# The final output's twelve stores: six move from SyncE's queue to GpSimd's

## The chip, the cores and the metric

The program runs on one core of a Trainium2 chip. The core has a matrix engine (PE, TensorE), three engines for elementwise work (DVE is VectorE, ACT is ScalarE, POOL is GpSimd), and SP (SyncE), which computes nothing and issues DMAs. A DMA is issued on the queue of an engine and carried out by the core's 16 DMA engines, which all queues share. The metric is the device time of one execution in microseconds; the median of three runs of the kernel before is 3333.95 us (3333.06 to 3337.2).

## The reference, cut to what matters

One inference step of a two-layer decoder for 256 prompt tokens and 64 sample tokens (8 sequences of 8), model width 2048. Layer 0 mixes tokens by retention, layer 1 by a pooling mixer; each is followed by a SwiGLU network of width 5632, with conditioned norms in front and gates behind. At the end stands one norm, and its result is the output that the change stores:

```
x = x + g2[:, None] * swiglu(h, ffn_w_in[i], ffn_w_out[i])      # last sub-layer of layer 1
return rmsnorm(x, final_norm_g), ...                             # y_prompt [1,256,2048], y_sample [8,8,2048]
```

All is float32, so the two y outputs are 320 rows of 8 KB, 2.62 MB in all. The states of the two mixers are outputs too; GpSimd's queue stores them long before the end.

## The kernel before, in words

The activations stay on chip, transposed: channels lie on partitions, 16 chunks of 128, and all 320 tokens lie side by side in a row. Weights stream in 512 KB blocks from HBM on SP's queue (`load`, L358); ACT and DVE split each block into two parts (L652, L963), and PE multiplies three products of parts with the tokens (`products`, L1493). Each engine runs its own program in written order, and semaphores with constant counts tie the programs together. Nothing plans the order at run time.

The last stage, around which the change lies, is this. When the last residual strips are done, ACT multiplies the 16 chunks by the final gain (`times_gain`, L687) and PE turns them back into token order, 128 columns at a time (`turn_out`, L2004 and L1472). The result falls into twelve tiles in PSUM: n = 3q + t, with q the quarter of 512 columns and t the token group (0 and 1 are the two prompt groups of 128 rows, 2 is the 64 sample rows). In between, PE sums the squares (L1573), DVE makes a variance of them (`factor_of_tokens`, L1002), and POOL raises it to the power of minus a half (`inverse_root`, L523). With this factor, DVE scales the six even tiles into SBUF (L1461) and counts up `y_staged[0]`; ACT scales the six odd tiles (`copy_out`, L681) and counts up `y_staged[1]`. The twelve results stand in twelve places, so nothing has to be stored before the next may be written. PE waits for the same counts before it writes over a tile of PSUM.

SP issues all twelve stores, in the order of n (L502 to L508), each after the count of its tile, and then waits for all of them (L509). A prompt tile is 128 rows of 2 KB (256 KB), a sample tile 64 rows of 2 KB (128 KB). POOL's last instruction is the power of minus a half (L620, by L523), and its queue carried its last DMAs in the pooling mixer. DMAs of POOL's queue are the states' loads and stores: `load_state` (L535), the sample state's store (`send`, L579: 1 MB each, in pieces of 2 KB) and the pool history (L610, L613: 30 KB each).

Of the kernel before, what the change touches and what calls it, by code (L numbers as in the profile page):

```python
# [34 lines left out]
P = 128  # L35
# [3 lines left out]
NS, TS = 8, 8  # L39
# [138 lines left out]
def decoder_step(nc, a, o):  # L178

    with ExitStack() as ctx:  # L180
# [3 lines left out]
        def sem(name):  # L184
            return ctx.enter_context(nc.semaphore(name))
# [3 lines left out]
        with ExitStack() as under:  # L189
# [61 lines left out]
        out_rows = ([big[:, 5120 + 512 * s:5632 + 512 * s] for s in range(6)]  # L251
                    + [f[:, 512 * s:512 * s + 512] for s in range(2) for f in
                       (vT[:, :, :].rearrange("p c t -> p (c t)"), v_s[:, :, :, :].rearrange("p c b t -> p (c b t)"),
                        v_tok[:, :, :].rearrange("p c t -> p (c t)"))])
# [72 lines left out]
        mix_in, m_pool, m_smp, n_sum = sem("mix_in"), sem("m_pool"), sem("m_smp"), sem("n_sum")  # L327
        m_f32, m_hi, m_lo = sem("m_f32"), sem("m_hi"), sem("m_lo")
        y_scaled, y_turned, y_staged = sem("y_scaled"), sem("y_turned"), [sem("y_staged0"), sem("y_staged1")]
        y_out = sem("y_out")  # L330


        strips = np.cumsum([8, H * 14, FF_STEPS * 12, 2 + 8, FF_STEPS * 12])
# [5 lines left out]

        def block_of(w, row, col):  # L340
            return w[bass.ds(row, 512), bass.ds(col, BN)].rearrange("(k p) c -> p k c", p=P)

        block = ctx.enter_context(nc.Block())

# [2 lines left out]
        def _(sp):  # L347
# [35 lines left out]
            def load_k16(w, cols, ada=False):  # L383
                for n in range(8):
                    load_block(block_of(w, 512 * (n % 4), cols[n // 4]), ada)

            def load_k4(w, row):
                for s in range(8):
                    load_block(block_of(w, row, BN * s))
# [24 lines left out]
            def load_first(g):  # L414

                j, k = FIRST[g]
                load_block(block_of(w_in, 512 * k, (VCOL, VCOL + BN, KCOL)[j]))
# [81 lines left out]
            load_k4(a["ffn_w_out"][1], (FF_STEPS - 1) * 512)  # L499


            for q in range(4):  # L502
                for t, rows in enumerate((P, P, NS * TS)):
                    n = 3 * q + t
                    dst = (o["y_prompt"][0, P * t:P * t + P, :] if t < 2 else
                           o["y_sample"].rearrange("b t d -> (b t) d"))[:, 512 * q:512 * q + 512]
                    sp.wait_ge(y_staged[n % 2], n // 2 + 1)
                    sp.dma_start(dst, out_rows[n][0:rows, :]).then_inc(y_out, 16)  # L508
            sp.wait_ge(y_out, 16 * 12)  # L509


        @block.gpsimd
        def _(pool):
# [7 lines left out]
            def inverse_root(src, dst, have, need, ready):  # L521
                pool.wait_ge(have, need)
                nc.gpsimd.tensor_tensor(dst, src, minus_half[:, 0:src.shape[1]], ALU.pow).then_inc(ready, 1)  # L523
# [15 lines left out]
            def add_squares(n, s):  # L539

                pool.wait_ge(n_sq, 8 * n - 4 + s + 1)
                if s > 1:
                    pool.wait_ge(n_part, PARTS[n] + s - 1)
                other = squares[n][0] if s == 1 else y[:, :, :]
                nc.gpsimd.tensor_tensor(y[:, :, :], other, squares[n][s % 2], ALU.add).then_inc(n_part, 1)  # L545
# [60 lines left out]
            for q in range(4):  # L606
# [4 lines left out]
                for b in range(NS):  # L611
                    rows = slice(USW * (b % 4) + TS, USW * (b % 4) + USW)
# [5 lines left out]
            for s in range(1, 7):  # L618
                add_squares(4, s)
            inverse_root(var[:, 0:3], rstd[:, 0:3], n_var, 5, n_rstd)  # L620


        @block.scalar
# [1422 lines left out]
```

## Time and profile before

| what | value |
|---|---|
| median of three runs | 3333.95 us (3333.06 to 3337.2) |
| profiled execution, and its span | 3339.98 us, 3338.2 us |
| PE busy | 3263.1 us (98%) |
| DVE, ACT, POOL busy | 51%, 32%, 4% |
| SP's queue (q1 hardware_dynamic) | 619.27 MB, 55.0% of the 16 engines |
| POOL's queue (q0 software_dynamic) | 75.02 MB, 7.0% |
| chain that ended last | PE 93%, DVE 3%, DMA 3% |

The profile's page gives one execution. The busy share of an engine counts only the time in which it computes; issuing a DMA is listed apart, under the engine's name with a q (SPq). A DMA share of 1.00 means that the 16 DMA engines had packets under way all the time; GB/s beside it says how much they moved. The span begins with the first and ends with the last recorded work, and the execution's own time is 1.8 us longer here.

### The profile page before, as it was taken

How to read it: one execution, taken by the hardware profiler on the slowest of the kernel's cores; microseconds unless marked ns; L12 is line 12 of the kernel's file. 1: busy time of each engine (PE TensorE's matmuls, PEld its weight loads, DVE VectorE, ACT ScalarE, POOL GpSimd, SP SyncE). 2: the span in 40 equal slices, each digit the busy share in tenths (PEclk: the TensorE clock that was granted, in tenths of full speed). 3: DMA queues.
4: the chain of work that ended last, by engine and by line, in shares of the span. 5: the costliest groups of instructions: out<-in, count | busy, mean ns of one | idle time of the engine just before them, and what ended most of it. 6: DMA issues, size and time to landing. Idle time of an engine off the chain costs nothing.

```text
span 3338.2 us, 54638 instructions
## 1 busy us (share of the span) xinstructions
PE 3263.1 (98%) x23675; PEld 3064.6 (92%) x23675; DVE 1706.9 (51%) x2656; ACT 1071.8 (32%) x1272; POOL 125.9 (4%) x168
## 2 busy tenths in 40 slices
PE   7999999999999989999999999998999999999999
PEld 5798898988999868999999999998899999999998
DVE  3336464554746665444444444446745555555555
ACT  2232323323233223233333323225333333333334
POOL 0000000000000010000000000002000000000001
PEclk8999999999999999999999999998899999999999
DMA  9966867768657576777667776663344444444443
GB/s 341 360 225 198 276 209 252 248 214 276 215 180 223 205 269 232 249 245 251 241 232 253 244 254 237 237 227 104 98 148 152 151 147 151 152 148 149 152 150 109
DMA packets 508338, 701.17 MB, mean 210 GB/s; under 512 B 22429, under 2 KB 428382, under 8 KB 507769
## 3 DMA queue, kind: packets, MB, share of 16 engines
q1 hardware_dynamic: 486464, 619.27, 55.0%
q0 software_dynamic: 20544, 75.02, 7.0%
q8 instruction: 187, 3.06, 0.4%
q10 hardware_dynamic: 1090, 3.39, 0.3%
q14 instruction: 53, 0.43, 0.0%
HBM read 656.11 MB, written 41.48 MB: 209 GB/s over the span
## 4 chain that ended last, share of the span: by engine, by line
PE 93%; DVE 3%; DMA 3%; ACT 1%; issue 0%; POOL 0%; ACTq 0%; SPq 0%; DVEq 0%; POOLq 0%
PE pair L1493 81%; PE adab L1506 4%; PE m L1472 1%; PE m L1765 1%; DMA sb_raw<-in_ada_w 1%; DMA sb_h_under<-in_ada_w 1%; PE m L1729 1%; PE adab L1611 1%; DVE sb_big L1292 1%; DVE sb_w_lo L963 0%; PE pair L1472 0%; PE m L1971 0%; PE m L1791 0%; PE m L1709 0%; DMA sb_raw<-in_ret_w_in 0%
## 5 line engine op out<-in xcount | busy, mean ns | idle before, releaser
L963 DVE TENSOR_TENSOR sb_w_lo<-sb_raw,sb_w_hi 128x1024 fp32r<-128x1024 f32 x792 | 966.4, 1223 | 1149.1 <-ACT sb_w_hi L652 1143.0
L652 ACT ACTIVATE sb_w_hi<-sb_raw 128x1024 fp32r<-128x1024 f32 x792 | 838.5, 1061 | 1864.5 <-PE pair L1493 1630.6
L1493 PE MATMUL pair<-sb_h_hi,sb_w_hi 128*128 128x320 f32 x4448 | 1035.3, 314 | 16.4 <-DVE sb_h_lo L1058 7.4
L1493 PE MATMUL pair<-sb_h_lo,sb_w_hi 128*128 128x320 f32 x4448 | 1018.5, 310 | 0.0
L1493 PE MATMUL pair<-sb_h_hi,sb_w_lo 128*128 128x320 f32 x4448 | 1018.2, 310 | 0.0
L1493 PEld LDWEIGHTS pair<-sb_h_hi,sb_w_hi 128*128 128x128 f32 x4448 | 746.7, 189 | 47.7 <-issue 40.6
L1493 PEld LDWEIGHTS pair<-sb_h_lo,sb_w_hi 128*128 128x128 f32 x4448 | 749.4, 189 | 0.0
L1493 PEld LDWEIGHTS pair<-sb_h_hi,sb_w_lo 128*128 128x128 f32 x4448 | 748.2, 189 | 0.0
L1493 PE MATMUL pair<-sb_y_hi,sb_w_hi 128*128 128x320 f32 x1840 | 424.2, 312 | 2.9 <-DVE sb_y_lo L1280 2.9
L1493 PE MATMUL pair<-sb_y_lo,sb_w_hi 128*128 128x320 f32 x1840 | 419.2, 309 | 0.0
L1493 PE MATMUL pair<-sb_y_hi,sb_w_lo 128*128 128x320 f32 x1840 | 419.1, 309 | 0.0
L1493 PEld LDWEIGHTS pair<-sb_y_hi,sb_w_hi 128*128 128x128 f32 x1840 | 305.8, 188 | 15.0 <-issue 8.5
L1493 PEld LDWEIGHTS pair<-sb_y_lo,sb_w_hi 128*128 128x128 f32 x1840 | 307.7, 188 | 0.0
L1493 PEld LDWEIGHTS pair<-sb_y_hi,sb_w_lo 128*128 128x128 f32 x1840 | 307.7, 188 | 0.0
L1077 DVE SCALAR_TENSOR_TENSOR sb_X<-pair,sb_mod,sb_X 128x256 f32<-128x256 f32 x302 | 132.3, 480 | 129.6 <-PE pair L1493 127.5
L1077 DVE SCALAR_TENSOR_TENSOR sb_X<-pair,sb_big,sb_X 128x256 f32<-128x256 f32 x174 | 76.2, 480 | 91.6 <-PE pair L1493 91.4
L849 ACT ACTIVATE sb_y_hi<-sb_rot 128x640 fp32r<-128x640 f32 x58 | 43.0, 741 | 123.7 <-DVE sb_rot L1363 90.3
L545 POOL TENSOR_TENSOR sb_rot<-sb_silu_g 128x640 f32<-128x640 f32 x3 | 5.2, 1720 | 1949.8 <-ACT sb_silu_g L698 1949.8
L1506 PE MATMUL adab<-sb_big,sb_csT 128*32 128x256 f32 x1288 | 77.5, 381 | 0.0
L1089 DVE TENSOR_TENSOR sb_X<-sb_X,sb_sample_tmp 128x128 f32<-128x128 f32 x248 | 72.8, 294 | 8.6
L1280 DVE TENSOR_TENSOR sb_y_lo<-sb_rot,sb_y_hi 128x640 fp32r<-128x640 f32 x58 | 47.9, 826 | 48.1 <-ACT sb_y_hi L849 48.1
L1292 DVE SCALAR_TENSOR_TENSOR sb_big<-sb_big,sb_table,m 128x512 f32<-128x512 f32 x96 | 65.9, 741 | 11.3 <-PE adab L1791 11.2
(294 smaller groups left out, 1542.1 us busy)
## 6 DMA issues: line engine op xcount, KB each, us to landing
sb_raw<-in_ffn_w_in SPq DMA_DIRECT2D x352, 512.0 KB, 3.5
sb_raw<-in_ret_w_in SPq DMA_DIRECT2D x192, 512.0 KB, 6.0
sb_raw<-in_ffn_w_out SPq DMA_DIRECT2D x176, 512.0 KB, 3.4
sb_big<-in_ada_w SPq DMA_DIRECT2D x161, 512.0 KB, 4.6
sb_raw<-in_ada_w SPq DMA_DIRECT2D x80, 512.0 KB, 5.1
sb_big<-in_state_ret POOLq DMA_DIRECT2D x32, 1024.0 KB, 8.2
sb_raw<-in_ret_w_out SPq DMA_DIRECT2D x64, 512.0 KB, 4.1
out_state_ret_sample<-sb_big POOLq DMA_DIRECT2D x32, 1024.0 KB, 5.9
```

Of the source, the lines that this page charges most:

```text
L652: A(w_hi[s][:, :, :], raw[slot][:, :, :], ACT.Copy).then_inc(hi_done, 1)
L849: A(hi[:, 2 * j:2 * j + 2, :], y[:, :, :], ACT.Copy).then_inc(y_rounded, 1)
L963: V.tensor_tensor(w_lo[s][:, :, :], raw[slot][:, :, :], w_hi[s][:, :, :].bitcast(F32), ALU.subtract)\
L1077: V.scalar_tensor_tensor(X[:, 2 * s + c, 0:TP], src[c][:, 0:TP], gate[:, chunk + 2 * s + c, 0:1], X[:, 2 * s + c, 0:TP], ALU.mult, ALU.add)
L1089: V.tensor_tensor(x, x, sample_tmp[:, j, :, :], ALU.add).then_inc(pair_free[j], 1)
L1280: V.tensor_tensor(lo[:, 2 * j:2 * j + 2, :], y[:, :, :], hi[:, 2 * j:2 * j + 2, :].bitcast(F32), ALU.subtract).then_inc(signal, 1)
L1292: last = V.scalar_tensor_tensor(s, s, by, four[j][:, :], ALU.mult, ALU.add)
L1472: return nc.tensor.transpose(out, src, ident[0:rows, 0:rows])
L1493: ins = MM(to[m], w[s][:, k, P * m:P * m + P], x[:, c, :], start=first and k == 0 and n == 0, stop=last and k == BK - 1 and n == 2)
L1506: ins = MM(adab[KPAD * j:KPAD * j + KPAD, 0:BN], csT[:, k, :], block[:, BN * j:BN * j + BN], start=k == 0, stop=k == DC - 1)
L1611: ins = MM(adab[at:at + KPAD, 0:BN], csT[:, 2 * i + k, :], pre[e][k][:, BN * f:BN * f + BN], start=i == 0, stop=i == 7)
L1729: ins = MM(mbank[2][:, :], k_tok[:, t, P * d:P * d + P], v_tok[:, t, :], start=t == 0, stop=t == 1)
```

## The change

Two small functions give the place and the number of rows of store n. SP's loop over twelve becomes a loop over the even n, whose tiles DVE stages, and SP waits for these six. POOL's program gets a loop at its end over the odd n, whose tiles ACT stages, with a semaphore of its own (`y_sent`), and waits for its six. What is computed, where it is staged, and the bytes stored are the same.

```
-            for q in range(4):
-                for t, rows in enumerate((P, P, NS * TS)):
-                    n = 3 * q + t
-                    dst = (o["y_prompt"][0, P * t:P * t + P, :] if t < 2 else
-                           o["y_sample"].rearrange("b t d -> (b t) d"))[:, 512 * q:512 * q + 512]
-                    sp.wait_ge(y_staged[n % 2], n // 2 + 1)
-                    sp.dma_start(dst, out_rows[n][0:rows, :]).then_inc(y_out, 16)
-            sp.wait_ge(y_out, 16 * 12)
+            for n in range(0, 12, 2):
+                sp.wait_ge(y_staged[0], n // 2 + 1)
+                sp.dma_start(out_part(n), out_rows[n][0:out_count(n), :]).then_inc(y_out, 16)
+            sp.wait_ge(y_out, 16 * 6)
...
             inverse_root(var[:, 0:3], rstd[:, 0:3], n_var, 5, n_rstd)
+            for n in range(1, 12, 2):
+                pool.wait_ge(y_staged[1], n // 2 + 1)
+                pool.dma_start(out_part(n), out_rows[n][0:out_count(n), :]).then_inc(y_sent, 16)
+            pool.wait_ge(y_sent, 16 * 6)
```

## Rows read from the trace of the kernel before

**Rows 1.** The chain of waits at the end: start us, us, what.
```profile
3326.16 3.21 PE pair L1472 x16
3329.36 1.31 PE m L1472 x12
3330.67 0.89 PE pair L1472 x8
3331.56 0.02 issue
3331.58 0.68 ACT sb_v_tok L681
```

**Rows 2.** Timeline of the end: start us, us, engine, line, operation, idle before.
```profile
3326.55 0.86 POOL L523 TENSOR_TENSOR sb_rstd<-sb_var,sb_minus_half 128x3 f32<-128x3 f32 x1 [4.33 <-DVE sb_var L1002]
...
3327.45 0.69 ACT L681 ACTIVATE sb_big<-m,sb_rstd 128x512 f32<-128x512 f32 x1 [2.44 <-POOL sb_rstd L523]
...
3328.23 0.83 SPq L508 DMA_DIRECT2D out_y_prompt<-sb_big  x2
...
3331.15 0.75 DVE L1461 TENSOR_SCALAR sb_v_s<-pair,sb_rstd 128x512 f32<-128x512 f32 x1
...
3334.49 0.62 SPq L508 DMA_DIRECT2D out_y_sample<-sb_v_tok  x1
```

**Rows 3.** Waits of SP's queue, last 60 us: waited for, us, times, longest.
```profile
SPq L180 <- DMA out_y_sample<-sb_v_tok: 2.7, 1, 2.7
```

**Rows 4.** DMA queues, 3328.2 to 3338.2: packets, MB, share of 16 engines.
```profile
q1 hardware_dynamic: 1472, 2.62, 78.6%
```

**Rows 5.** Windows of the end: engines' busy, granted clock, DMA share, GB/s.
```profile
3328.50:3329.00 0.50, 0.50 (x5) 0.50 (x4) 0.50 (x2) 0.27 (x2) 0.00 (x0) 0.68 0.00 0
...
3329.50:3330.00 0.50, 0.50 (x7) 0.50 (x6) 0.50 (x2) 0.30 (x2) 0.00 (x0) 1.00 1.02 381
...
3330.50:3331.00 0.50, 0.50 (x7) 0.50 (x6) 0.50 (x1) 0.31 (x2) 0.00 (x0) 1.00 1.00 242
...
3332.50:3333.00 0.50, 0.00 (x0) 0.00 (x0) 0.00 (x0) 0.00 (x0) 0.00 (x0) 1.00 0.94 238
...
3329.00:3337.00 8.00, 2.55 (x24) 2.28 (x22) 2.66 (x4) 2.70 (x4) 0.00 (x0) 0.92 0.97 323
```

**Rows 6.** POOL's own DMAs, by tile: duration ns min/median/max, start us.
```profile
L579 POOL DMA_DIRECT2D out_state_ret_sample<-sb_big x32: 754/754/790, 311.7 to 1244.6; - x32
...
DMA to landing us min/median/max: 5.5/5.9/11.2
...
L613 POOL DMA_DIRECT2D out_state_pool_sample<-sb_v_tok x16: 499/499/516, 2317.9 to 2345.7; - x16
```

**Rows 7.** A store of POOL's queue beginning: timeline, then windows.
```profile
1223.71 0.74 DVE L1292 SCALAR_TENSOR_TENSOR sb_big<-sb_big,sb_table,adab 128x512 f32<-128x512 f32 x1
...
1224.74 0.79 POOL L579 DMA_DIRECT2D out_state_ret_sample<-sb_big  x1 [20.11 <-DVE sb_big L1292]
...
1225.00:1225.50 0.50, 0.50 (x6) 0.50 (x5) 0.47 (x3) 0.00 (x0) 0.50 (x1) 1.00 0.00 0
1225.50:1226.00 0.50, 0.50 (x5) 0.50 (x5) 0.50 (x2) 0.21 (x1) 0.03 (x1) 1.00 0.16 33
```

**Rows 8.** DMA queues, 1230 to 1232: POOL's store alone.
```profile
DMA packets 180, 0.73 MB, mean 367 GB/s; under 512 B 1, under 2 KB 1, under 8 KB 180
...
q0 software_dynamic: 180, 0.73, 102.1%
```

**Rows 9.** DMA queues, 1232 to 1234: POOL's store beside SP's loads.
```profile
DMA packets 181, 0.43 MB, mean 213 GB/s; under 512 B 15, under 2 KB 98, under 8 KB 181
...
q0 software_dynamic: 98, 0.34, 80.2%
q1 hardware_dynamic: 83, 0.08, 14.3%
```

**Rows 10.** DMA queues, 1149 to 1165: stores beside loads, a longer stretch.
```profile
DMA packets 2395, 6.09 MB, mean 380 GB/s; under 512 B 144, under 2 KB 1168, under 8 KB 2394
...
q1 hardware_dynamic: 1747, 3.55, 62.5%
q0 software_dynamic: 647, 2.52, 38.5%
```

**Rows 11.** One window of that stretch, by itself.
```profile
1160.00:1161.00 1.00, 1.00 (x10) 0.99 (x7) 0.96 (x2) 0.00 (x0) 0.57 (x1) 1.00 1.03 421
```

More of the change, by code:

```diff
@@ L329, in decoder_step @@
         y_scaled, y_turned, y_staged = sem("y_scaled"), sem("y_turned"), [sem("y_staged0"), sem("y_staged1")]
-        y_out = sem("y_out")
+        y_out, y_sent = sem("y_out"), sem("y_sent")
         strips = np.cumsum([8, H * 14, FF_STEPS * 12, 2 + 8, FF_STEPS * 12])
@@ L341, in block_of, with out_part, out_count @@
             return w[bass.ds(row, 512), bass.ds(col, BN)].rearrange("(k p) c -> p k c", p=P)
+        def out_part(n):
+            q, t = divmod(n, 3)
+            rows = o["y_prompt"][0, P * t:P * t + P, :] if t < 2 else o["y_sample"].rearrange("b t d -> (b t) d")
+            return rows[:, 512 * q:512 * q + 512]
+        def out_count(n):
+            return P if n % 3 < 2 else NS * TS
         block = ctx.enter_context(nc.Block())
```

## The prediction, made before the changed kernel was run

> **What bounds the kernel now.** I read the page's shares first (PE is busy for 98% of the span), then the end of the chain of waits, then the timeline of the last 12 us, and last the DMA windows under it. Up to 3326 us the change touches no instruction, so only the end can move. There the reader is to see three clocks running out one after the other. Compute ends first: the chain goes through PE's transposes to ACT's last scaled tile, which starts at 3331.58 and ends at 3332.26 [rows 1]. SP's issues end second: the first begins at 3328.23, the last ends at 3334.49 + 0.62 = 3335.11 [rows 2]. The DMA engines end last. They are idle until 3329, and from 3329 to 3337 they are busy for a share of 0.97 at 323 GB/s [rows 5]; in this time they move nearly all of the 2.62 MB that SP's queue carries there [rows 4]. SP's final wait, 2.7 us long, is for the last store [rows 3], and the span ends at 3338.2.
>
> So the last 5.9 us after ACT are neither compute nor issuing: they are bytes. Twelve issues in 3335.11 - 3328.23 = 6.88 us offer 2.62 / 6.88 = 381 GB/s, and the DMA engines take 323. What splits SP's issues over two queues therefore moves something that is not late. The time can change only through the moment at which the DMA engines start, the rate at which they move these stores, and what lies behind the last byte.
>
> There is one irregularity in the rate. It is 381 GB/s in the half microsecond from 3329.5, and 242 and 238 in those from 3330.5 and 3332.5 [rows 5]. By bytes these dips fall where the sample tiles of 64 rows stand in the order: after two prompt tiles, 0.52 MB at about 370 GB/s or 1.4 us, the third store is a sample tile, and 3329.0 + 1.4 = 3330.4. I take the dips as the sample tiles' price. One is 0.131 MB: at 240 it takes 0.55 us, at 381 it would take 0.34, so it costs 0.2 us, and four cost 0.8.
>
> **The change, part by part.** The sum is made against the profiled execution: span 3338.2, own time 3339.98, which is 6.03 us above the median of the runs.
>
> *Six issues leave SP.* At 6.88 / 12 = 0.57 us each this takes 3.4 us off SP's program. They lie beside the transfers, so they are worth nothing by themselves. SP's last issue then comes right after DVE's last tile, 3331.15 + 0.75 = 3331.90 [rows 2], thus near 3332.5 instead of 3335.11. The order of the stores changes with it: SP's second store is now the sample tile n = 2, not n = 1. If the cover went (fast DMA engines), SP's saving would be worth at most what lies between the end of its issues and the end of staging, 3335.11 - 3332.26 = 2.9 us.
>
> *Six issues come onto POOL.* A store there takes 0.50 us to issue when small and 0.75 us when it is 1 MB [rows 6]; these lie between, and I take 0.75, the row with 2 KB pieces on 128 partitions. POOL has nothing queued in front of them: its last work ends at 3326.55 + 0.86 = 3327.41 [rows 2], and nothing stands behind them but its final wait. ACT's tiles come at 3328.14 (3327.45 + 0.69) and then up to 3332.26, some 0.82 us apart, so POOL keeps pace with them and its last issue ends near 3332.26 + 0.3 + 0.75 = 3333.3. The 0.3 is what lay between DVE's end at 1224.45 and POOL's issue at 1224.74 [rows 7]. That is 1.8 us before SP's last issue ended until now.
>
> *The start.* POOL's queue is slow to begin: after an issue at 1224.74 the DMA engines showed nothing until 1225.5 and a share of 0.16 until 1226.0 [rows 7], so I take first bytes near 1.2 us after the issue; SP's began some 0.8 us after 3328.23. But the first store stays on SP. Its 0.26 MB last until about 3329.7 at 360 to 380 GB/s; the next SP store (n = 2) can be issued at 3328.9, and POOL's first bytes come near 3328.14 + 0.3 + 1.2 = 3329.6. The DMA engines do not run dry in between, so nothing is paid here. If n = 2 were late, the hole would be 0.3 us at most.
>
> *The rate with two queues writing.* No row shows two queues storing at once. The nearest rows: POOL's queue alone with a store of 2 KB pieces moved 0.73 MB in 2 us, 367 GB/s [rows 8]; a store on POOL beside loads on SP ran at 380 GB/s over 16 us [rows 10], with single microseconds at 421 [rows 11], but fell to 213 over two others, where POOL's queue alone held 80% of the engines' time for 0.34 MB [rows 9]. The 2.62 MB take 2.62 / 421 = 6.2 us at the upper end and 2.62 / 213 = 12.3 us at the lower one, against 2.62 / 323 = 8.1 us now: from 1.9 us gained to 4.2 us lost. Between these ends I go by the nearest in kind, stores of 2 KB pieces: SP's half as now, 1.31 / 323 = 4.05 us, and POOL's half at its own rate, 1.31 / 367 = 3.57 us, in all 7.6 us, 0.5 us less. Since a sample tile now passes beside a prompt tile of the other queue, some of the 0.8 us of dips may fill too; I take 0.2 of it, so 0.7 us in all.
>
> *The end.* Both final waits stand beside each other, SP's for its six and POOL's for its six; the later counts. SP's last store now is a prompt tile, POOL's the last sample tile. I cost this at nothing.
>
> The Trainium skill speaks against my half microsecond: "DMA: Bandwidth & Descriptors", section "Rules for kernel authors", says that spreading DMAs over several issuing engines does not raise bandwidth, because all run on the same 16 DMA engines, and only saves issue time. Rows 4 and 5 agree that one queue alone keeps the engines 97% busy; rows 8 and 5 leave room, since equally busy engines move 367 or 323 GB/s. By this rule the sum is the second rival below.
>
> The sum: 3339.98 - 0.7 = 3339.3 for an execution like the profiled one, and 3333.95 - 0.7 = 3333.3 us for the median.
>
> **The rivals.**
>
> *Nothing moves.* The stores' rate is set by where they go and how they lie, not by the queue. For it speaks the share of 0.97 with one queue [rows 5]; against it the 367 GB/s of POOL's store [rows 8]. The result is 3333.95, by the scatter of three runs anywhere from 3333 to 3335.
>
> *The two queues hinder each other.* The place is the stretch from 3329.6, when POOL's first bytes meet SP's, to the end. The price is the rate of rows 9: if it holds for the whole stretch the loss is 4.2 us, to 3338.1; if for two microseconds, as in that row, 2 x (323 - 213) / 323 = 0.7 us, to 3334.6. It decides from the point where the mean rate falls below 323. For it speaks that the row shows it as soon as SP's loads met a running store; against it, that the longer stretch of both ran at 380 [rows 10].
>
> *POOL cannot issue while DVE works.* The issues would wait for DVE's end at 3331.90, six of them at 0.75 us would end at 3336.4, and the last would land about 1.8 us later, near 3338.2: no loss that shows, since SP's half fills the engines until then, 3329 + 4.05. The Trainium skill has such a rule in "SBUF — State Buffer", section "Who interferes with whom": a VectorE operation in a mode that uses both ports keeps GpSimd from writing descriptors. Rows 7 show POOL's issue at 0.79 us beside a busy DVE, so I give it little.
>
> *The change does not do what it says.* POOL's stores would appear in the same queue as SP's. Rows 6 and 8 show POOL's stores in q0 throughout; I leave this at nearly nothing.
>
> **How the numbers follow.** The forecast, 0.2 to 1.5 us gained, has 0.50; nothing moves 0.25; hindrance 0.17, most of it in its small form; POOL held up 0.06; the rest 0.02. 0.2% is 6.7 us, which is about what a measurement of this kernel can tell from no change. No case reaches it: a gain of 6.7 us would end the span before ACT's last tile is written (3332.26 against 3338.2 - 6.7 = 3331.5), and a loss of 6.7 us needs 2.62 / 14.8 = 177 GB/s throughout, below the 213 of the worst two microseconds above. What is left for both is scatter between runs, of which three spread over 4.1 us. So faster 0.02, same 0.95, slower 0.03. The range, 3331.2 to 3336.8, takes the upper gain (3332.0) with scatter below and the small form of hindrance (3334.6) with two microseconds of scatter above; the full hindrance at 3338.1 is left out.
>
> **What would show it.** In the changed kernel's profile q0 should carry 1.31 MB in the last 10 us and q1 as much; POOL's issues should take 0.5 to 0.8 us each and begin 0.3 us after ACT's tiles; SP's last issue should stand near 3332, and the DMA engines should still run without a hole from about 3329.0, but be done at 3336.4 instead of 3337.1. If the GB/s of the half microseconds stays at 323 in the mean, the second case is right; if it falls below 300 while both queues are active, the third. My forecast is wrong if the DMA engines have a hole, or if the time moves by more than 2 us either way, since no term here is as large but the unknown rate.

## The result, and the profile after

The changed kernel takes 3339.48 us in the median of 20 runs, the kernel before 3333.22 us in 20. The ratio is 1.0017 (95% interval 1.0011 to 1.0023): 5.7 us slower, between 3.7 and 7.7. One of the 20 runs after the change, 4558 us at a granted clock of 0.65, is a slow one and does not count in the ratio. The result is just inside the 0.2% band and above the top of the range, on the side of a loss, to which the forecast gave 0.17.

The two profiled executions hide this. Their spans are 3338.0 us after and 3338.2 before, because the profiled execution of before was a long one, 6.8 us above the median. They have to be laid on each other at a mark in front of the change. I take the start of ACT's first scaled tile, 3327.45 before [rows 2] and 3320.94 after. From there to the end of the span it is 3338.2 - 3327.45 = 10.75 us before and 3338.0 - 3320.94 = 17.06 after: 6.3 us more. So the whole of the loss lies behind the mark.

The timeline of the end after the change (start us, us, engine, line, operation), which answers to [rows 2]:

```profile
3320.94 0.69 ACT L689 ACTIVATE sb_big<-m,sb_rstd 128x512 f32<-128x512 f32 x1 [2.19 <-POOL sb_rstd L527]
...
3321.72 0.36 SPq L512 DMA_DIRECT2D out_y_prompt<-sb_big  x1
3321.93 1.16 POOL L627 DMA_DIRECT2D out_y_prompt<-sb_big  x2 [1.02 <-ACT sb_big L689]
...
3323.69 1.30 SPq L512 DMA_DIRECT2D out_y_prompt<-sb_vT  x1
...
3324.19 0.68 ACT L689 ACTIVATE sb_v_tok<-pair,sb_rstd 64x512 f32<-64x512 f32 x1 [0.19 <-PE pair L1480]
...
3325.04 1.44 SPq L512 DMA_DIRECT2D out_y_sample<-sb_v_tok  x1
3325.16 0.54 POOL L627 DMA_DIRECT2D out_y_sample<-sb_v_tok  x1 [0.32 <-ACT sb_v_tok L689]
3326.52 1.76 SPq L512 DMA_DIRECT2D out_y_prompt<-sb_v_s  x1
```

POOL issues as forecast, 0.54 to 0.6 us each and 0.3 us behind ACT's tile where it has to wait for one (its issues are rows of POOL itself and count as its busy time; SP's stand under SPq). SP's issues, though, stretch to 1.3, 1.4 and 1.8 us. Its last ends at 3328.28, which is 7.3 us behind the mark; the forecast's 3332.5 was 5.05 behind it.

The DMA windows after the change (engines' busy, granted clock, DMA share, GB/s), which answer to [rows 5], with the mean of the whole stretch at the end:

```profile
3322.50:3323.00 0.50, 0.50 (x7) 0.50 (x5) 0.50 (x2) 0.50 (x2) 0.50 (x2) 1.00 0.81 307
...
3324.50:3325.00 0.50, 0.00 (x0) 0.00 (x0) 0.48 (x1) 0.37 (x1) 0.34 (x1) 1.00 1.04 176
...
3329.50:3330.00 0.50, 0.00 (x0) 0.00 (x0) 0.00 (x0) 0.00 (x0) 0.00 (x0) 0.50 0.84 180
...
3331.00:3331.50 0.50, 0.00 (x0) 0.00 (x0) 0.00 (x0) 0.00 (x0) 0.00 (x0) 0.50 0.39 139
3331.50:3332.00 0.50, 0.00 (x0) 0.00 (x0) 0.00 (x0) 0.00 (x0) 0.00 (x0) 0.50 0.17 57
...
3322.50:3332.50 10.00, 1.65 (x16) 1.38 (x13) 2.48 (x4) 2.19 (x4) 2.80 (x6) 0.79 0.85 262
```

The same bytes take 10 us at 262 GB/s instead of 8 at 323. There are dips to 176 and 180, and at the end the share falls off over more than a microsecond. Nothing is moved after 3332.5, but the span goes on until 3338.0. What SP waits for, last 17 us (waited for, us in total, times, longest), answers to [rows 3]:

```profile
SPq L180 <- PEq L180: 5.0, 1, 5.0
SPq L180 <- DMA out_y_prompt<-sb_v_s: 4.5, 1, 4.5
```

SP waits 4.5 us for its last store, until 3328.28 + 4.5 = 3332.8, and then 5.0 us more at the end of the program (L180), where all engines meet at a barrier. Before, that second wait was 0.2 us:

```profile
SPq L180 <- PEq L180: 0.2, 1, 0.2
```

The row names PE's sequencer as what came last, but PE had long been done. What was late does not stand in the views of the timeline and of the waits. It is a drain, the instruction by which a program has an engine finish what it has under way. The closing block of both kernels has one for each engine, and POOL's was late. The view of that block's line, L180, shows it (duration in ns, three times the same, then the start in us), before and after:

```profile
L180 POOLq DRAIN  x1: 6459/6459/6459, 3326.5 to 3326.5; - x1
```

```profile
L180 POOLq DRAIN  x1: 6026/6026/6026, 3331.8 to 3331.8; - x1
```

Before, the row begins while POOL's power of minus a half still runs; 5.6 us of it lie behind that, and it ends at 3333.0, 5 us before SP comes to the barrier. After, it begins when POOL's last store has landed (3325.16 + 6.4 = 3331.6) and ends at 3337.8, with the program.

### The profile page after: what moved, and what is told of

Same layout as the page of the kernel before. It is cut to its first block, busy times and chain, and to the rows that moved or that the text cites. A ratio compares the mean times of both kernels' runs of the same rounds, so it can differ in the third digit from the quotient of the medians.

```text
span 3338.0 us, 54639 instructions
## 1 busy us (share of the span) xinstructions
PE 3256.5 (98%) x23675; PEld 3060.0 (92%) x23675; DVE 1706.7 (51%) x2656; ACT 1070.5 (32%) x1272; POOL 128.9 (4%) x174
## 4 chain that ended last, share of the span: by engine, by line
PE 92%; DVE 3%; DMA 3%; ACT 1%; issue 0%; POOL 0%; ACTq 0%; SPq 0%; DVEq 0%; POOLq 0%
PE pair L1501 81%; PE adab L1514 4%; DMA sb_raw<-in_ada_w 1%; PE m L1480 1%; PE m L1737 1%; PE m L1773 1%; DMA sb_h_under<-in_ada_w 1%; DVE sb_big L1300 1%; PE adab L1619 1%; DVE sb_w_lo L971 0%; DMA sb_big<-in_ada_w 0%; PE m L1979 0%; PE m L1799 0%; PE m L1717 0%; PE pair L1480 0%
```

## The experiments

Three theories. **A**: POOL's closing drain takes some 5 us behind POOL's last instruction; before, it ran beside the stores, and now it stands behind them. **B**: the two queues hinder each other, and all of the loss is transfer. **C**: the stores of POOL's queue report their completion late. Two of the results raised questions of their own, M and Q on the transfer, F and W on the drain; they stand in the expectations.

This table has the results; the third column is from the start of ACT's first scaled tile to the end of the span, the fourth SP's wait on the closing barrier, the fifth POOL's closing drain by its row. In before, e2, e7 and e12 that row begins 0.6 to 0.9 us before POOL's instruction ahead of it ends. Expectations that count from SP's first issue begin 0.78 us later.

| kernel | ratio to before (95% interval) | mark to end, us | barrier, us | closing drain, us |
|---|---|---|---|---|
| before | 1 | 10.75 | 0.2 | 6.46 |
| changed | 1.0017 (1.0011 to 1.0023) | 17.06 | 5.0 | 6.03 |
| e1_pool_waits_only | 1.0014 (1.0005 to 1.0023) | 16.32 | 5.7 | 5.54 |
| e2_sp_waits_for_both | 1.0009 (1.0000 to 1.0017) | 13.74 | 2.4 | 8.34 |
| e3_change_without_drain | 1.0000 (0.9991 to 1.0009) | 12.40 | 0.2 | none |
| e4_before_without_drain | 0.9999 (0.9990 to 1.0008) | 10.94 | 0.2 | none |
| e5_pool_waits_for_staging | 0.9999 (0.9991 to 1.0008) | 12.34 | 1.6 | 5.54 |
| e6_all_stores_on_pool_no_drain | 1.0004 (0.9995 to 1.0013) | 12.00 | 0.2 | none |
| e7_odd_stores_on_scalar_queue | 1.0002 (0.9993 to 1.0011) | 10.94 | 0.3 | 6.46 |
| e9_two_drains | 1.0014 (1.0005 to 1.0024) | 16.44 | 5.6 | 5.54, then 0.04 |
| e10_drain_early | 1.0000 (0.9991 to 1.0009) | 10.78 | 0.2 | 0.05 (early one 6.46) |
| e11_drain_after_last_pool_dma | 0.9999 (0.9990 to 1.0007) | 10.84 | 0.2 | 0.05 (early one 6.43) |
| e12_last_store_alone_on_pool | 1.0005 (0.9996 to 1.0015) | 13.52 | 2.8 | 6.73 |
| e13_change_after_early_drain | 1.0007 (0.9998 to 1.0016) | 12.17 | 0.2 | 0.54 (early one 6.43) |

One thing differs between these executions beside the edits: TensorE's granted clock in the staging. ACT's last scaled tile ends 3.9 us behind the mark where the clock is 1.00 (2.4 GHz) throughout, as in the changed kernel, and up to 6.6 us where it is 0.50 (1.2 GHz) for most of it. The end of the stores does not follow this: with all of them on SP the last byte moves about 10 us behind the mark, whether staging ends at 3.9 us (e9) or at 6.4 (e10).

**POOL ends late, without a store (e1).** On the kernel before:

```
             inverse_root(var[:, 0:3], rstd[:, 0:3], n_var, 5, n_rstd)
+            pool.wait_ge(y_out, 16 * 12)
```

> The kernel before, all twelve stores on SP, with one wait added: GpSimd's program waits at its end for all twelve stores (as SP does), so that it ends late, as in the changed kernel, without issuing any store. Theory A (GpSimd's own end work behind its last instruction, the drain in front of the closing barrier, takes some 5 us; before it ran beside the stores, in the changed kernel it stands behind them): about 5 us slower than before, ratio 1.0015, and SP's last wait on the barrier near 5 us instead of 0.2. Theory B (the two queues hinder each other in the transfers, and GpSimd's end costs nothing): no change, 1.0000. Theory C (the stores of GpSimd's queue report their completion late): no change, since none is issued there.

One wait on POOL, with all stores where they were, brings a ratio of 1.0014, most of the loss. SP's waits in this kernel:

```profile
SPq L180 <- PEq L180: 5.7, 1, 5.7
SPq L180 <- DMA out_y_sample<-sb_v_tok: 2.8, 1, 2.8
```

The store is waited for about as long as before [rows 3], and the barrier takes 5.7 us instead of 0.2. B and C cannot explain this; the drain's row, 5.54 us, fills that wait.

**SP waits for POOL's stores (e2).** On the changed kernel:

```
-            sp.wait_ge(y_out, 16 * 6)
+            sp.wait_ge(y_out, 16 * 6)
+            sp.wait_ge(y_sent, 16 * 6)
...
-            pool.wait_ge(y_sent, 16 * 6)
```

> The changed kernel, but SP waits for GpSimd's six stores and GpSimd ends after its last issue. Theory A: the drain starts some 7 us earlier and hides again, if it doesn't itself wait for the stores; what is left over before is the slower transfer, 1 to 1.5 us (DMA engines busy for 9.7 us instead of 8.2), so ratio about 1.0004, 4 to 5 us faster than the changed kernel. Theory B: as the changed kernel, 1.0017. Theory C: as the changed kernel, 1.0017, with SP now shown waiting for a store of GpSimd's queue until the end.

Half right. By the trace 3.3 us come back (17.06 to 13.74) where 4 to 5 were expected, and 2.4 us of the barrier are left; the two intervals of the timings overlap. The drain's row lasts from 3329.42 to 3337.76. POOL's last issue ends at 3329.98, so a drain of 6.0 us behind it would have ended at 3336.0. It was held up by something; POOL's last store landed at 3329.44 + 5.3 = 3334.7. And 0.8 us of what comes back is transfer: SP's wait for the stores ended 11.0 us behind the mark here, 11.8 in the changed kernel and 10.4 before.

**The closing barrier without the drain (e3, e4).** On the changed kernel and on the kernel before, the same line:

```
-        block = ctx.enter_context(nc.Block())
+        block = ctx.enter_context(nc.Block(no_gpsimd_drain=True))
```

> The changed kernel with the program's closing barrier in the form that leaves out GpSimd's drain. Theory A: 5 us faster than the changed kernel, ratio to before 1.0003 to 1.0005. Theory B and theory C: as the changed kernel, 1.0017.

> The kernel before with the same form of the closing barrier, without GpSimd's drain. Theory A: no change, since the drain ended beside the stores (0.2 us of waiting on the barrier there); 0 to 0.3 us faster, ratio 1.0000. Theories B and C: no change as well; if it gains several us, the drain was not hidden before, and A is wrong about the cover.

As theory A has it: the changed kernel is back at 1.0000, and the kernel before gains nothing. SP's waits in e3:

```profile
SPq L180 <- DMA out_y_prompt<-sb_v_s: 4.5, 1, 4.5
...
SPq L180 <- PEq L180: 0.2, 1, 0.2
```

POOL still waits for its six stores here, so neither that wait nor the barrier costs anything; the drain does. The trace keeps 12.40 - 10.75 = 1.65 us, which is the transfer; the timing cannot tell that from nothing.

**How far the cover reaches (e5).** On the kernel before:

```
             inverse_root(var[:, 0:3], rstd[:, 0:3], n_var, 5, n_rstd)
+            pool.wait_ge(y_staged[1], 6)
```

> The kernel before, with GpSimd waiting at its end for ACT's six scaled tiles only (no store issued there, no wait for a store), so its last instruction moves from the power of minus a half to ACT's last tile, some 5 us later. Theory A with a fixed drain of 5.0 to 5.7 us behind GpSimd's last instruction: it ends at 4.0 + 5.7 = 9.7 us after SP's first issue, where the span ended 9.97 us after it before: no change, ratio 1.0000, wait on the barrier 0.2 us. If the drain were longer than 6 us, or any late end of GpSimd cost 5 us whatever runs beside it: 1.0002 to 1.0014.

The ratio is as expected, the trace is not: 1.6 us on the barrier. In this execution ACT's last scaled tile ended 6.36 us behind the mark, not 4.81 as before: it waited for PE's transposes, and TensorE's granted clock was 0.50 until 4.5 us behind the mark, where before it rose 1.4 us behind it [rows 5]; the window of that rise (columns as above, the granted clock third from the end):

```profile
3324.00:3324.50 0.50, 0.50 (x5) 0.50 (x5) 0.50 (x1) 0.00 (x0) 0.00 (x0) 0.71 1.04 365
```

The drain of 5.54 us stood behind POOL's last instruction; with the signals around it that makes 6.0 us, and 6.36 + 6.0 = 12.3 is the end that was measured. With staging as fast as before, 4.81 + 6.0 = 10.8 would have ended together with the stores. The "no change" is thus a near miss, not a proof of a wide cover.

**Whose transfer is slow (e6, e7).** All twelve stores on POOL, without the drain; then the odd six on ACT's queue, with the drain:

```
-            for n in range(1, 12, 2):
-                pool.wait_ge(y_staged[1], n // 2 + 1)
+            for n in range(12):
+                pool.wait_ge(y_staged[n % 2], n // 2 + 1)
...
                 copy_out(n)
+                act.wait_ge(y_staged[1], n // 2 + 1)
+                act.dma_start(out_part(n), out_rows[n][0:out_count(n), :]).then_inc(y_sent, 16)
```

> All twelve stores on GpSimd's queue, none on SP's, closing barrier without GpSimd's drain; SP and GpSimd both wait for them. It asks for the 1.5 us by which the stores of the changed kernel take longer (11.62 us from SP's first issue to the end without the drain, 9.97 before). Theory M (two queues storing at once hinder each other): one queue alone moves 2.62 MB at 330 to 367 GB/s again, so 9.4 to 10.2 us from the first issue to the end, ratio 1.0000. Theory Q (stores of GpSimd's queue are slow by themselves, the more of them the slower): twice the loss, 13 us, ratio 1.0008 to 1.0010.

> The six odd stores on ScalarE's own queue, each behind its tile, the other six on SP; GpSimd ends where it did in the kernel before, with the drain left in. Theory A: no 5 us, the wait on the barrier stays at 0.2 us. For the transfer: theory M: 11 to 11.6 us from SP's first issue to the end, as in the changed kernel without the drain; theory Q: 9.5 to 10.2 us, as before, since no store is GpSimd's. Ratio 1.0000 to 1.0004; the forecast's 0.5 us of gain would be a ratio of 0.9998, which the timing does not tell from no change, so the trace decides.

The second of these falls against M: two queues that store at once, SP's and ACT's, are as fast as one (10.94 us from the mark to the end; 308 GB/s over their 8.5 us). It is one execution, with late staging (6.6 us behind the mark), so a small gain is not excluded. But Q in its form, the more stores on POOL the slower, falls too: all twelve end at 12.00, six at 12.40. By the traces, stores on POOL's queue cost something alone and more beside SP's: 1.25 us for all twelve, of which 0.6 is POOL's late start and most of the rest a transfer of 8.8 us instead of 8.3; 1.65 for six, which start on time and take 9.8 us. In e2 six took 9.1 us; why was not tried. One sample store alone on POOL (e12) cost the transfer nothing that shows. The DMA queues over the last 12 us of each (packets, MB, share), first six on POOL without the drain (e3), then all on POOL (e6), then SP and ACT (e7):

```profile
DMA packets 1152, 2.62 MB, mean 219 GB/s; under 512 B 192, under 2 KB 192, under 8 KB 1152
## 3 DMA queue, kind: packets, MB, share of 16 engines
q1 hardware_dynamic: 736, 1.31, 38.4%
q0 software_dynamic: 416, 1.31, 32.6%
```

```profile
q0 software_dynamic: 832, 2.62, 67.4%
```

```profile
q1 hardware_dynamic: 736, 1.31, 36.1%
q10 hardware_dynamic: 736, 1.31, 32.8%
```

The 192 packets under 512 B are 16 for each store. Without them POOL's half goes in 416 - 96 = 320 packets of 4.1 KB and SP's in 640 of 2 KB. The engines are at work for 71.0, 67.4 and 68.9% of the 12 us, and in the kernel before for 78.6% of 10 us [rows 4], which is 65.5% of 12. So the mixed case costs them 0.7 us more work, and the rest of its 1.65 us is idle time, in the long tail seen above. Which of the 16 come late there was not tried.

**Is it the drain, and what does it clear (e9, e10, e11)?** Each on the kernel of e1: a second drain behind the wait; one ahead of the wait; one in the pooling mixer behind the last wait for DMAs of POOL's queue.

```
             pool.wait_ge(y_out, 16 * 12)
+            nc.gpsimd.drain()
...
+            nc.gpsimd.drain()
             pool.wait_ge(y_out, 16 * 12)
...
                 pool.wait_ge(u_out[half], 16 * 9 * 2)
+            nc.gpsimd.drain()
```

> The kernel of the first experiment (all stores on SP, GpSimd waits for them at its end) with one more drain on GpSimd behind that wait, so that two stand in a row. Theory A with the drain as the whole of the 5 us: the first drain costs 5 to 5.7 us and the second as much again, 10 us in all against the kernel before, ratio 1.0030, wait on the barrier 10 to 11 us. If the 5 us is a cost of GpSimd's waking from a wait, or of the barrier, or if a second drain finds nothing to do: 1.0014 to 1.0018.

> The kernel of the first experiment (all stores on SP, GpSimd waits for them at its end) with one drain put ahead of that wait, directly behind the power of minus a half, where it runs beside the stores. Theory F (a drain has its 5 us of work to do once, for what GpSimd did since the drain before; a second one with nothing but a wait between finds nothing): the closing drain is free, ratio 1.0000, wait on the barrier 0.2 to 0.5 us. Theory W (the 5 us come with any drain that follows a long wait): as in the first experiment, 1.0014, wait on the barrier 5.6 us.

> The kernel of the first experiment with one more drain far earlier, in the pooling mixer, where GpSimd has just waited for the last DMA of its queue; after it GpSimd only computes (six additions and the power of minus a half in the last stage) and waits for the stores. Theory F1 (what the drain clears are DMAs of GpSimd's queue): the closing drain is free, ratio 1.0000, wait on the barrier 0.2 to 0.5 us. Theory F2 (it clears computing too) and theory W: as in the first experiment, 1.0014 and 5.6 us.

The second drain costs nothing: 5.6 us on the barrier, as with one, so theory A in the form "every drain takes 5 us" is wrong. With a drain ahead of the wait the closing one is free, so a drain has its work once (F), and a long wait in front of it is not the cost (W). And with a drain some 950 us earlier, behind which POOL only computes, the closing one is free as well (F1). The closing rows of e9 and e11, and the row of another drain, which stands on POOL at the start of every one of these kernels (here of before):

```profile
L180 POOLq DRAIN  x1: 40/40/40, 3341.1 to 3341.1; - x1
```

```profile
L180 POOLq DRAIN  x1: 47/47/47, 3327.2 to 3327.2; - x1
```

```profile
L2037 POOLq DRAIN  x1: 171/171/171, 0.3 to 0.3; - x1
```

A cost that grows with computing would have left about 1 us in e11, an estimate: 7 of POOL's 39 additions and powers stand behind the early drain. Nor is it the price of a program's first drain: that one stands ahead of all DMAs and takes 0.17 us. What is left as the drain's work are the 119 DMAs of POOL's queue. SP's waits in e11:

```profile
SPq L180 <- DMA out_y_sample<-sb_v_tok: 2.6, 1, 2.6
...
SPq L180 <- PEq L180: 0.2, 1, 0.2
```

**One store on POOL (e12).** On the changed kernel, with SP taking every n but 11:

```
+            for n in range(12):
+                if n != 11:
+                    sp.wait_ge(y_staged[n % 2], n // 2 + 1)
...
+            sp.wait_ge(y_sent, 16)
...
+            for n in range(11, 12):
```

> Only the last store (n = 11, 128 KB) on GpSimd's queue, the other eleven on SP; SP waits for all, GpSimd ends with its issue. GpSimd's issue ends some 4.9 us after SP's first. Theory A with a drain of 5.7 us that runs whether or not the store has landed: the end at 10.6 to 10.8 us after SP's first issue, against 9.97 before, ratio 1.0002. If the drain's work starts only when the store has landed (about 9.4 us): the end at 12.5 to 15 us, ratio 1.0008 to 1.0015. In the kernel where SP waits for both it was 12.97 us.

From SP's first issue to the end it is 3333.6 - 3320.86 = 12.74 us, nearer to the second expectation. But staging was late here as in e5, and POOL's issue ended at 3327.27; with 5.5 us behind it the drain would have ended at 3332.8, and its row ends at 3326.64 + 6.73 = 3333.4. The store landed at 3326.67 + 3.9 = 3330.6, 2.8 us ahead of that; in e2 that distance was 3.0. So a drain is held up by stores that are under way; that it then needs 3 us more would fit the two runs, but no run takes this apart.

**The change, with the queue cleared earlier (e13).** The changed kernel with the early drain of e11.

> The changed kernel with one more drain on GpSimd in the pooling mixer, behind the wait for the DMAs that its queue had carried until then, so that the closing drain has only the six output stores to clear instead of all the queue's DMAs (some 119 and six). If the drain's time grows with the DMAs since the drain before: 5.7 us become 0.3 us, the loss against before falls to the transfer's 1.5 us, ratio 1.0004, wait on the barrier below 1 us. If it is a fixed time for any DMA since the last drain: as the changed kernel, 1.0017, wait on the barrier about 5 us.

```profile
SPq L180 <- DMA out_y_prompt<-sb_v_s: 4.5, 1, 4.5
SPq L180 <- PEq L180: 0.2, 1, 0.2
```

```profile
L180 POOLq DRAIN  x1: 539/539/539, 3331.7 to 3331.7; - x1
```

With only six stores to clear, the closing drain takes 0.54 us. It ends at 3332.2 and SP's wait for its own store at 3326.31 + 1.71 + 4.5 = 3332.5, so it does not show. The times add up: six stores behind the 119 DMAs make 6.03 us of 5.54, and six behind an early drain 0.54 of 0.05, 0.49 us both times. So the cost grows with what the queue has carried since the last drain. It does so in proportion neither to bytes nor to the number of DMAs, since 1.31 MB in six add 0.49 us and 75 MB in 119 make 5.5; what sets it was not tried. What remains, 12.17 - 10.75 = 1.4 us by the trace and 1.0007 (0.9998 to 1.0016) by timing, is the transfer.

No version beats the kernel before; e4, e7, e10 and e11 cannot be told from it.

## Why the prediction was wrong

**The bound.** Right: the end is bytes, and issues are not late. E7 shows it from the other side: six issues taken off SP, two queues storing, 10.94 us against 10.75. The Trainium skill's rule that spreading DMAs over issuing engines gives no bandwidth ("DMA: Bandwidth & Descriptors", "Rules for kernel authors") holds in this run; with POOL as the second queue there was a loss, which the rule does not say. (The prediction calls the rule's case the second rival; its time is that of the first, nothing moves.)

**"The end. Both final waits stand beside each other ... I cost this at nothing."** This is the step that failed, and with it the sentence that nothing stands behind POOL's issues but its final wait. Behind the wait stood the drain of the closing block. Before, POOL's last instruction ended at 3327.41 [rows 2], so the drain had until 3338 to hide, 10.6 us for 5.6. The change moved POOL's last instruction to the end and uncovered it: 17.06 - 12.40 = 4.7 us. The profile of before held the drain's row, 6.46 us, but only in the view by line L180, which was not asked for; the barrier's 0.2 us said that all engines were there in time, not that they had nothing to do. The prediction's own sign of being wrong, a move of more than 2 us, came true.

**The rate with two queues.** The sum took 0.7 us of gain (7.6 us for the bytes, with 0.2 from filled dips); it was 1.4 to 1.65 us of loss (0.7 in e2), and the size lay inside the bounds, at a mean of 262 GB/s between 213 and 421. POOL's 367 GB/s [rows 8] came from a 1 MB store; the twelve output stores alone on its queue moved at 297 GB/s over 8.8 us (e6).

**Six issues leave SP.** They saved nothing and did not come early: an SP issue beside POOL's stores took up to 1.76 us. It cost nothing either, since bytes set the end.

**The rivals.** Hindrance was the nearest: about 1.5 us of it was there, 0.7 to 4.2 were its bounds. But e7 shows that it belongs to POOL's queue beside SP's and not to any pair of queues. POOL held up by DVE did not happen: its issues take 0.54 to 0.6 us beside a busy DVE. The bound on a large loss, "177 GB/s throughout", considered transfer alone, and so left the drain out of the range.

## What to carry to other kernels

Before an engine is given the last work of a program, ask what its end costs when nothing runs beside it, and whether its end before was only hidden; an engine's last instruction on the timeline is not its end, and the view by the closing block's line shows what follows. If GpSimd's queue has carried many DMAs, a drain placed where GpSimd is idle anyway takes this off the end, as the traces of e11 and e13 show; here, though, the plainest answer is to leave the stores where they were. And compare two profiled executions from a common mark ahead of the change, not by their spans.

## What the runs showed of the hardware that I had not expected

A drain on GpSimd took 5.54 us when its queue had carried 119 DMAs since the start, all long landed, the last of them nearly a millisecond earlier (e1, e5, e9); 6.03 us with six stores more (the changed kernel); 0.54 us after six stores alone (e13); 0.04 to 0.05 us directly behind another drain, or behind one with only computing and waiting in between (e9, e10, e11). GpSimd's queue put 2 KB rows into packets of 4.1 KB where SP's and ACT's queues kept 2 KB, and yet the kernels with six or twelve stores on it ended 1.25 to 1.65 us later (e6, e13, e3). Stores from SP and ACT together ran as fast as from SP alone (308 GB/s over 8.5 us against 314 over 8.3).
